# A hybrid encoder layer on eight cores: another order of the first tiles, packed value products for both branches, and low halves made on GpSimd in the last products

## The chip, the cores and the metric

The kernel runs on the eight NeuronCores of one Trainium2 chip. All cores run the same program; each makes 64 of the 512 tokens of the output and needs all 512 for keys and values. No core waits for another. The metric is device time in microseconds of the slowest core: 705.97 us is the median of three runs (705.77 to 708.28).

Five engines of a core work from queues of their own: TensorE (PE; PEld is its weight load), VectorE (DVE), ScalarE (ACT), GpSimd (POOL) and SyncE (SP), which here only issues DMAs. Semaphores order them.

## What is computed

One layer with 512 tokens of width 2048, all in float32:

```python
h = rms(x, norm_g)
u = h @ w_in          # hq hi hf_fwd hf_bwd hgate | nq nk nv ngate | m_a m_b
oa = rms(hgrn2_bidir(hq, hi, hf_fwd, hf_bwd), hgrn_onorm)   # 8 heads, gated recurrence, both directions
ya = (oa * silu(hgate)) @ w_branch_a
ob = neighbourhood_attention(rms(nq), rms(nk), nv, na_rpb)  # 8 heads, 8 x 16 window on an 8 x 64 grid
yb = (ob * silu(ngate)) @ w_branch_b
x  = x + (sigmoid(m_a) * ya + sigmoid(m_b) * yb) @ w_out
x  = x + (p @ w_ple) * sigmoid(rms(x, ple_norm) @ w_ple_gate)
```

## The kernel before

**Split products.** A float32 product is made from two fp32r halves of each operand: high is the rounded copy, low is what is left. TensorE multiplies high by high, high by low and low by high. ScalarE makes a high half (`split_hi`, L480), VectorE the low one (`split_lo`, L707) as raw minus high.

**Units.** The work is a list of 340 units (`PLAN`), each with one weight block of 128 x 1024 (512 KB) or, for an `x` unit, 128 x 512 of the tokens. All engines walk this list in the same order. SP loads unit after unit into ten raw buffers (`RAW`) and, later, into eleven spare ones and four that hold the first weights of branch B early (`EARLY`); a load waits until the unit that used the buffer before is multiplied. High halves lie in a ring of six (`HIGH`), so a high half waits for the sixth split unit before it. The low half is written in place of the raw block.

The units come in this order:

- Head tiles: per head four units `z` (main direction with 512 tokens, other direction with 256, each in two halves of eight contraction pieces) and two `key` units (512 tokens). Between them stand the side units `own` of eight groups (HQ, NQ, HG, NG, MA, MA1, MB, MB1): this core's 64 tokens, high and low half side by side as 128 stationary columns (`own_hl`), times a 128 x 1024 weight block, four matmuls of 512 columns (L1110, L1111). A head tile has 24 matmuls (L1128 to L1130).
- First mixing stage (HGRN2, b = 0): 16 `x` units (L1146 to L1148) that mix the tokens by the core's attention matrix, each followed by a `val` unit with the value weights (L1159). Two PLE groups of two units stand among them.
- Second mixing stage (neighbourhood attention, b = 1): again 16 `x` and 16 `val` units, there with separate matmuls for the high and the low half (L1164, L1165).
- The last four products: A, A1, B, B1 (eight units each), OUT, OUT1, GATE, GATE1 (16 units each). Here some units are not split but multiplied plainly in float32 (`plain_unit`, L1117): positions 1 and 5 of eight in A and B, 1, 3 and 6 of eight in OUT and GATE, 32 of the 96 units.

**What is written beside the units.** A head's chain (gates, scans, decays, pair products, scores, softmax) is spread over the positions of the list by the table `AT`: an entry says behind how many units an engine does that step. GpSimd only makes the distances of a head's decays (`distances`, L440, six operations of 128 x 128 with two SBUF operands) and issues small DMAs. After a group, ScalarE copies the upper 64 partitions of its two PSUM banks (`copy_low`, L494) and VectorE adds the lower ones (`add_low`, L720).

**The beginning.** x comes in eight pieces of 512 KB. For each of 16 contraction pieces ScalarE makes the high half (L615) and the square (L620), VectorE the low half (L740) and the sum of two squares (L964), and TensorE sums the squares over the partitions with ones (`sum_squares`, L1236, eight times). The first two units are the two halves of one head tile and wait for each piece. The 64 own tokens are scaled by their norm, split once more and kept (`own_f`, `own_hl`, L966, L762, L637, L764) before the first side group.

The few lines that matter most:

```python
PLAIN = [unit[0] == "own" and unit[1] >= G_A and unit[2] % 8 in ((1, 3, 6) if unit[1] >= G_OUT else (1, 5)) for unit in PLAN]
# TensorE, unit u
if PLAIN[u]:
    pe.wait_ge(raw_ready[RAW_BUF[u]], 16 * RAW_USE[u])
else:
    pe.wait_ge(s["lo_done"], ORDER[u])
# VectorE, behind the first units
for u in range(STARTED, N_UNITS):
    if not PLAIN[u]:
        split_lo(u)
```

## Time and profile before

| | us |
|---|---|
| median of three runs | 705.97 |
| profiled execution, its own time | 712.93 |
| span of its slowest core (core 2) | 711.4 |
| span of core 5 | 705.3 |
| TensorE busy, core 2 | 655.6 (92%) |
| VectorE busy | 554.4 (78%) |
| ScalarE busy | 467.9 (66%) |
| GpSimd busy | 53.2 (7%) |
| DMA, hardware queue | 76.2% of 16 engines, 174.11 MB |

TensorE's share is an average: matmuls overlap and their ends are modelled, so a busy TensorE can still lose time between two matmuls. How long a unit takes is better read from the distance between the starts of its first matmul and the next unit's. The stages of the list are found by the first and last start of a line: L1128 (head tiles) begins at 13.4 us on core 5, L1159 (first values) at 432.7, L1165 (second values) ends at 552.7, and L1117 (plain units) at 693.1. A row of stretches has, behind the stretch and its length, the busy time of PE, PEld, DVE, ACT and POOL with the number of instructions, the granted TensorE clock, the mean busy share of the 16 DMA engines and the rate. Times in the rows below are microseconds from the span's start of the core named.

### The profile page before, as it was taken

Reading aid. Unit: us, or ns where it says so; the run is one execution under the profiler, and the core shown is the slowest. Engines: PE = TensorE matmul, PEld = TensorE weight load, DVE = VectorE, ACT = ScalarE, POOL = GpSimd, SP = SyncE. Lnnn points to the kernel's source line nnn. Section 1 sums busy time; section 2 is a strip of 40 time slices with the busy share of each in tenths; the row PEclk is TensorE's granted clock in tenths of the full one; section 3 lists DMA queues with packets and bytes.
Section 4 is the critical chain, followed back from the end, with each engine's and each line's share of the span. In section 5 each row is a group of like instructions: output and inputs, shape, how many; then the busy total and the mean of one; then the engine's idle time right before and its main releaser. Section 6 shows DMA issues by size and latency. Waiting matters only on the chain.

```text
span 711.4 us, 11002 instructions; the slowest of 8 cores (700.0 to 711.4 us)
## 1 busy us (share of the span) xinstructions
PE 655.6 (92%) x3316; PEld 492.3 (69%) x3316; DVE 554.4 (78%) x674; ACT 467.9 (66%) x590; POOL 53.2 (7%) x75
## 2 busy tenths in 40 slices
PE   2899899799999999999999998998999998999983
PEld 1587668587787787877878767887999644444431
DVE  3787899779978989789887688787966788757843
ACT  4868768658876777686766567667646674636641
POOL 1001000402002020030010200000000000000000
PEclk9999999999999999999999999999958999999997
DMA  8958999865786876986958458899957999999920
GB/s 227 328 179 231 301 329 299 244 195 178 220 291 206 269 239 210 281 275 202 321 164 297 161 162 272 278 227 335 358 192 221 326 338 327 313 326 337 340 82 22
DMA packets 52809, 179.69 MB, mean 253 GB/s; under 512 B 6080, under 2 KB 6080, under 8 KB 52688
## 3 DMA queue, kind: packets, MB, share of 16 engines
q1 hardware_dynamic: 51280, 174.11, 76.2%
q0 software_dynamic: 1472, 4.88, 2.9%
q8 instruction: 28, 0.46, 0.3%
q14 instruction: 29, 0.24, 0.1%
HBM read 177.40 MB, written 1.57 MB: 252 GB/s over the span
## 4 chain that ended last, share of the span: by engine, by line
PE 73%; DVE 9%; ACT 7%; issue 7%; POOL 2%; DMA 1%; ACTq 0%; DVEq 0%; SPq 0%; POOLq 0%
PE ps L1110 12%; PE ps L1111 10%; PE ps L1128 9%; PE ps L1129 9%; PE ps L1130 9%; PE ps L1117 7%; ACT w_hl L480 4%; DVE w_hl L707 3%; PE ps L1146 3%; PE ps L1147 3%; PE ps L1148 3%; POOL lev_k L440 2%; PE ps L1159 2%; PE ps L1165 2%; PE ps L1164 2%
## 5 line engine op out<-in xcount | busy, mean ns | idle before, releaser
L707 DVE TENSOR_TENSOR w_hl<-w_raw,w_hl 128x1024 fp32r<-128x1024 f32 (+1 forms) x252 | 288.2, 1176 | 17.9 <-ACT w_hl L480 17.4
L480 ACT ACTIVATE w_hl<-w_raw 128x1024 fp32r<-128x1024 f32 (+1 forms) x252 | 245.8, 1013 | 35.3 <-DMA w_raw<-weights 18.8
L1128 PE MATMUL ps<-h_hl,w_hl 128*128 128x512 f32 (+1 forms) x384 | 141.1, 367 | 17.0 <-DVE w_hl L707 16.8
L1129 PE MATMUL ps<-h_hl,w_hl 128*128 128x512 f32 (+1 forms) x384 | 136.6, 356 | 0.0
L1130 PE MATMUL ps<-h_hl,w_hl 128*128 128x512 f32 (+1 forms) x384 | 136.5, 356 | 0.0
L1110 PE MATMUL ps<-w_hl,own_hl 128*128 128x512 f32 x256 | 103.7, 405 | 8.5 <-DVE w_hl L707 6.3
L1111 PE MATMUL ps<-w_hl,own_hl 128*128 128x512 f32 x256 | 100.4, 392 | 0.0
L1128 PEld LDWEIGHTS ps<-h_hl,w_hl 128*128 128x128 f32 x384 | 73.0, 190 | 33.2 <-issue 23.2
L1129 PEld LDWEIGHTS ps<-h_hl,w_hl 128*128 128x128 f32 x384 | 73.0, 190 | 12.2 <-issue 2.2
L1130 PEld LDWEIGHTS ps<-h_hl,w_hl 128*128 128x128 f32 x384 | 72.9, 190 | 10.3
L1110 PEld LDWEIGHTS ps<-w_hl,own_hl 128*128 128x128 f32 x256 | 48.1, 188 | 24.0 <-issue 14.0
L707 DVE TENSOR_TENSOR spare_low<-spare,w_hl 128x1024 fp32r<-128x1024 f32 (+1 forms) x53 | 57.6, 1105 | 7.0 <-ACT w_hl L480 7.0
L440 POOL TENSOR_TENSOR lev_k<-cum_w 128x128 f32<-128x128 f32 x48 | 40.4, 872 | 200.1 <-DVE cum_o L796 200.1
L1111 PEld LDWEIGHTS ps<-w_hl,own_hl 128*128 128x128 f32 x256 | 48.2, 188 | 8.6
L480 ACT ACTIVATE w_hl<-spare 128x1024 fp32r<-128x1024 f32 (+1 forms) x53 | 49.5, 959 | 5.7 <-PE ps L1111 5.7
L494 ACT ACTIVATE g_tmp<-ps 64x512 f32<-64x512 f32 x38 | 20.5, 589 | 41.4 <-PE ps L1111 39.1
L579 ACT ACTIVATE mix_hl<-ps,vec 128x512 fp32r<-128x512 f32 x32 | 22.0, 686 | 34.0 <-PE ps L1148 33.8
L720 DVE TENSOR_TENSOR g_sum<-ps,g_tmp 64x512 f32<-64x512 f32 x34 | 21.7, 677 | 28.9 <-ACT g_tmp L494 28.6
L1164 PE MATMUL ps<-w_hl,mix_hl 128*128 128x128 f32 x128 | 33.2, 296 | 3.6 <-DVE mix_hl L904 3.5
L904 DVE SCALAR_TENSOR_TENSOR mix_hl<-ps,vec,mix_hl 128x512 fp32r<-128x512 f32 x32 | 23.9, 746 | 14.9 <-ACT mix_hl L579 14.8
L1164 PEld LDWEIGHTS ps<-w_hl,mix_hl 128*128 128x128 f32 x128 | 27.9, 218 | 4.2 <-issue 4.1
L1146 PE MATMUL ps<-att_h_hl,w_hl 128*128 128x512 f32 x64 | 25.3, 395 | 0.0
(218 smaller groups left out, 986.0 us busy)
## 6 DMA issues: line engine op xcount, KB each, us to landing
w_raw<-weights SPq DMA_DIRECT2D x247, 512.0 KB, 6.7
spare<-weights SPq DMA_DIRECT2D x57, 512.0 KB, 9.4
x_in<-x_feat SPq DMA_DIRECT2D x8, 512.0 KB, 13.2
w_raw<-x_tok SPq DMA_DIRECT2D x13, 256.0 KB, 5.0
early<-weights SPq DMA_DIRECT2D x4, 512.0 KB, 6.6
spare<-x_col SPq DMA_DIRECT2D x8, 256.0 KB, 9.7
w_raw<-x_col SPq DMA_DIRECT2D x8, 256.0 KB, 10.3
both<-bias POOLq DMA_DIRECT2D x8, 128.0 KB, 3.7
```

The costliest lines, as they stand in the source:

```text
L440: last = GT(o, v, ref.to_broadcast([P, 2, n, 2 * half]), ALU.subtract)
L480: A(high(u), raw(u), ACT.Copy).then_inc(s["hi_done"], 1)
L707: TT(low(u), raw(u), high(u).bitcast(F32), ALU.subtract).then_inc(s["lo_done"], 1)
L904: STT(mix_hl[:, k % 2, :, 1, :], turned(MIX_BANK[k % 2]), norm_col(k), mix_hl[:, k % 2, :, 0, :].bitcast(F32), ALU.mult, ALU.subtract).the ...
L1110: MM(o, side, hi(u, halves(c)), start=first, stop=False)
L1111: mm = MM(o, side, lo(u, halves(c)), start=False, stop=last)
L1117: mm = MM(ps[0:OWN, BANKS[g][c], :], side, raw(u)[:, halves(c)], start=False, stop=last)
L1128: MM(out_ps, hi(u, c), h_hl[:, kk, 0, tok], start=kk == 0, stop=False)
L1129: MM(out_ps, hi(u, c), h_hl[:, kk, 1, tok], start=False, stop=False)
L1130: mm = MM(out_ps, lo(u, c), h_hl[:, kk, 0, tok], start=False, stop=kk == KT - 1)
L1146: MM(o, hi(u, c), high, start=t == 0, stop=False, skip_group_check=True)
L1164: MM(o, mix_hl[:, k % 2, h], hi(u, c), start=k == 0 and h % 4 == 0, stop=False, skip_group_check=True)
```

## The change

- **Order at the start.** The first units are the first halves of three tiles (main, other, key of head 0) and then their second halves. x comes in two pieces of 256 KB and seven of 512 KB; six units are loaded and split among them at written places (`LOAD_BEHIND`, `SPLIT_BEHIND`). Squares are made later and added by fours; four sums on TensorE, at places of the third to fifth unit, in another bank.
- **Own tokens.** `own_f` and `own_hl` go. The low halves of h are stored with their blocks of 64 tokens in reverse order, so that the own tokens' high half and low half lie next to each other in `h_hl`, and the side groups take them from there. The norm factor is put on when a group is summed: ScalarE's copy has a scale, VectorE's sum is a `scalar_tensor_tensor`.
- **Values.** The second branch's values are made like the first's: one matmul of 256 columns for high and low half, into the same four banks, and summed like the first's. Its first unit waits for the first branch's sums (`val_added`).
- **PLE.** The first PLE group stands at x(0, 11) alone; the second behind x(1, 0).
- **Buffers.** 12 raw buffers, nine spare ones; `val` units use raw buffers alone. SP waits for the last MB1 unit before the first early weight.
- **The table of places.** `AT`, the counts of side units between tiles and the places of the values', merge and residual steps are other numbers.
- **The last products.** One unit in eight is plain (position 5). Of the split units behind the second values every third, apart from the last three units, has its low half made by GpSimd.
- **GpSimd's queue** walks the units and does its steps at places instead of one after the other.

The core of the diff:

```diff
-RAW, HIGH = 10, 6
-STARTED = 4
-SPARE = (2, 4, 2, 3)
-OWN_FIRST = (0, 0, 0, 0, 3, 2, 7, 7, 11, 2)
-OWN_NEXT = (3, 4, 2, 3, 1, 3)
+RAW, HIGH = 12, 6
+SPARE = (4, 2, 3)
+START_TILES = [("z", 0, 0, 0), ("z", 0, 1, 0), ("key", 0, 0), ("z", 0, 0, 1), ("z", 0, 1, 1), ("key", 0, 1)]
+STARTED = len(START_TILES)
+X_PIECES = [(0, 1), (1, 2)] + [(k, k + 2) for k in range(2, KT, 2)]
+LOAD_BEHIND = (0, 2, 4, 7, 7, 8)
+SPLIT_BEHIND = (0, 3, 7, 12, 13, 14)
+SQUARED_BEHIND = (2, 3, 3, 6, 7, 9, 9, 9, 14, 14, 14, 15, 15, 15, 15, 15)
+SUMS_BEHIND = {(2, 3): 0, (3, 0): 1, (3, 6): 2, (4, 0): 3}
+OWN_FIRST = (0, 0, 0, 0, 1, 5, 10, 7, 7, 2)
+OWN_NEXT = (3, 3, 3, 1, 3, 3)
...
-PLAIN = [unit[0] == "own" and unit[1] >= G_A and unit[2] % 8 in ((1, 3, 6) if unit[1] >= G_OUT else (1, 5)) for unit in PLAN]
+PLAIN = [unit[0] == "own" and unit[1] >= G_A and 0 < unit[2] < (H if unit[1] < G_OUT else KT) - 1 and unit[2] % 8 in (PLAIN_AB if unit[1] < G_OUT else PLAIN_OUT if unit[1] < G_GATE else PLAIN_GATE)
+         for unit in PLAN]
...
+BY_POOL = [not PLAIN[u] and LAST[G_ON] < u < N_UNITS - 3 and ORDER[u] % 3 == 1 for u in range(N_UNITS)]
+POOL_ORDER = np.cumsum(BY_POOL).tolist()
+VECTOR_ORDER = np.cumsum([not p and not b for p, b in zip(PLAIN, BY_POOL)]).tolist()
...
-                            sp.wait_ge(s["unit_done"], K1[H - 1] + 1)
+                            sp.wait_ge(s["unit_done"], LAST[G_MB1] + 1)
...
+            def split_lo(u):
+                pool.wait_ge(s["hi_done"], ORDER[u])
+                GT(low(u), raw(u), high(u).bitcast(F32), ALU.subtract).then_inc(s["pool_lo_done"], 1)
...
-                    TT(dst[:, halves(c)], ps[0:OWN, BANKS[g][c], :], g_tmp[:, halves(c)], ALU.add).then_inc(s["summed"], 1)
+                    if g < G_PLE:
+                        STT(dst[:, halves(c)], ps[0:OWN, BANKS[g][c], :], rstd_own[:, :], g_tmp[:, halves(c)], ALU.mult,
+                            ALU.add).then_inc(s["summed"], 1)
...
-                r = rstd[:, OTHERS:S].rearrange("p (a t) -> p a t", a=1).to_broadcast([P, KT, OWN])
-                TT(own_f[:, :, :], own_f[:, :, :], r, ALU.mult).then_inc(s["own_normed"], 1)
-                dve.wait_ge(s["own_hi"], 1)
-                TT(own_hl[:, :, 1, :], own_f[:, :, :], own_hl[:, :, 0, :].bitcast(F32), ALU.subtract).then_inc(s["own_lo"], 1)
...
-                        o = ps[:, BANKS[G_ON][h // 4], (h % 4) * P:(h % 4 + 1) * P]
-                        MM(o, mix_hl[:, k % 2, h], hi(u, c), start=k == 0 and h % 4 == 0, stop=False, skip_group_check=True)
-                        mm = MM(o, mix_hl[:, k % 2, h], lo(u, c), start=False, stop=k == KT - 1 and h % 4 == 3, skip_group_check=True)
+                    if b and k == 0 and h % 2 == 0:
+                        pe.wait_ge(s["val_added"], h + 2)
+                    o = ps[:, VALUE_BANKS[h // 2], (h % 2) * 2 * P:(h % 2 + 1) * 2 * P].rearrange("p (n c) -> p n c", c=P)
...
                 if PLAIN[u]:
                     pe.wait_ge(raw_ready[RAW_BUF[u]], 16 * RAW_USE[u])
+                elif BY_POOL[u]:
+                    pe.wait_ge(s["pool_lo_done"], POOL_ORDER[u])
                 else:
-                    pe.wait_ge(s["lo_done"], ORDER[u])
+                    pe.wait_ge(s["lo_done"], VECTOR_ORDER[u])
```

## Rows read from the trace of the kernel before

**Rows 1.** Spans and mean granted TensorE clock of cores.
```profile
core 2: 711.4 us, clock 0.975
...
core 5: 705.3 us, clock 0.982
```

**Rows 2.** Stretches of core 5: length, busy us by engine, clock, DMA share, GB/s.
```profile
0.00:52.90 52.90, 36.32 (x149) 26.23 (x150) 33.54 (x53) 34.64 (x51) 3.01 (x9) 1.00 0.76 236
52.90:159.50 106.60, 98.13 (x522) 77.25 (x521) 90.23 (x109) 77.39 (x89) 12.29 (x13) 0.97 0.84 268
159.50:311.00 151.50, 150.31 (x811) 122.21 (x812) 130.17 (x162) 112.45 (x134) 18.74 (x26) 1.00 0.79 242
...
413.90:423.50 9.60, 8.35 (x64) 6.03 (x64) 8.66 (x11) 6.91 (x9) 0.00 (x0) 1.00 0.61 204
...
494.20:552.90 58.70, 54.99 (x458) 54.03 (x457) 49.30 (x64) 38.65 (x58) 0.00 (x0) 0.97 0.95 300
552.90:601.10 48.20, 43.65 (x145) 21.80 (x144) 38.57 (x38) 29.25 (x36) 0.00 (x0) 0.96 1.00 326
601.10:646.90 45.80, 45.01 (x145) 21.02 (x146) 31.85 (x32) 23.51 (x28) 0.00 (x0) 1.00 1.00 329
646.90:694.90 48.00, 45.70 (x136) 20.20 (x134) 29.60 (x32) 25.09 (x31) 1.08 (x2) 0.96 0.63 197
```

**Rows 3.** TensorE lines, core 5, first 52.9 us: busy, mean ns, idle before.
```profile
L1128 PE MATMUL ps<-h_hl,w_hl 128*128 128x512 f32 x25 | 14.2, 566 | 13.4 <-DVE w_hl L707 13.4
...
L1236 PE MATMUL ps<-x_sq,ones 128*128 128x512 f32 x16 | 9.4, 673 | 3.2 <-DVE w_hl L707 1.6 <-DVE h_hl L740 1.4 <-issue 0.2
```

**Rows 4.** The chain that ended last, core 2: start, length, engine, line.
```profile
465.95 0.95 PE ps L1159 x8
...
620.83 1.86 PE ps L1117 x4
623.84 1.86 PE ps L1117 x4
```

**Rows 5.** ScalarE lines of core 5, first 40 us.
```profile
L615 ACT ACTIVATE h_hl<-x_in,vec 128x512 fp32r<-128x512 f32 x16 | 11.4, 710 | 2.6 <-DMA x_in<-x_feat 2.6
L620 ACT ACTIVATE x_sq<-x_in 128x512 f32<-128x512 f32 x16 | 9.9, 618 | 2.5 <-PE ps L1236 2.5
L480 ACT ACTIVATE w_hl<-w_raw 128x1024 fp32r<-128x1024 f32 x5 | 5.2, 1043 | 0.0
```

**Rows 6.** VectorE lines of core 5, second mixing stage, 494.2 to 552.9 us.
```profile
L904 DVE SCALAR_TENSOR_TENSOR mix_hl<-ps,vec,mix_hl 128x512 fp32r<-128x512 f32 x16 | 11.9, 745 | 4.1 <-ACT mix_hl L579 4.1
...
L731 DVE TENSOR_TENSOR g_sum<-ps,g_tmp 64x256 f32<-64x256 f32 x4 | 1.6, 408 | 0.9 <-ACT part L508 0.9
```

**Rows 7.** VectorE lines of core 5, last four products, 553 to 695 us.
```profile
L707 DVE TENSOR_TENSOR spare_low<-spare,w_hl 128x1024 fp32r<-128x1024 f32 x33 | 39.3, 1216 | 4.7 <-ACT w_hl L480 4.7
...
L720 DVE TENSOR_TENSOR g_sum<-ps,g_tmp 64x512 f32<-64x512 f32 x16 | 10.2, 676 | 20.3 <-ACT g_tmp L494 20.2
```

**Rows 8.** TensorE in order of time, core 5: a second-branch value unit, first matmul and next unit's.
```profile
545.73 0.22 PE L1164 MATMUL ps<-w_hl,mix_hl 128*128 128x128 f32 x1
...
547.47 0.33 PE L1146 MATMUL ps<-att_n_hl,w_hl 128*128 128x256 f32 x1
```

**Rows 9.** TensorE's waits, core 5, 494 to 553 us: total, times, longest.
```profile
PE ps L1164 <- DVE mix_hl L904: 3.5, 3, 2.4
```

**Rows 10.** GpSimd in order of time, core 2, a head with VectorE idle.
```profile
60.68 2.20 POOL L440 TENSOR_TENSOR lev_k<-cum_w 128x128 f32<-128x128 f32 x6 [13.86 <-DVE cum_o L796]
```

**Rows 11.** GpSimd and VectorE in order of time, core 2, 128.4 to 131.8 us.
```profile
128.35 3.59 POOL L440 TENSOR_TENSOR lev_k<-cum_w 128x128 f32<-128x128 f32 x1
...
129.32 2.34 DVE L707 TENSOR_TENSOR w_hl<-w_raw,w_hl 128x1024 fp32r<-128x1024 f32 x2
```

**Rows 12.** GpSimd and VectorE in order of time, core 2, 216.5 to 216.7 us.
```profile
216.37 0.44 POOL L440 TENSOR_TENSOR lev_k<-cum_w 128x128 f32<-128x128 f32 x1
...
216.48 1.42 DVE L707 TENSOR_TENSOR w_hl<-w_raw,w_hl 128x1024 fp32r<-128x1024 f32 x1
```

More of the change, by code:

```diff
@@ L104, in unit_plan @@
                 plan.append(("val", b, k - 1))
-            if b == 0 and k in (7, 11):
-                own(G_PLE + (k == 11), 0, PT)
+            if b == 0 and k == 11:
+                own(G_PLE, 0, PT)
+            if b and k == 0:
+                own(G_PLE1, 0, PT)
         plan.append(("val", b, KT - 1))
@@ new lines @@
+    turn_prob=after(ATT, 10, h1=12, h7=14), place_soft=after(ATT, 17, h0=14, h1=14, h7=20),
+)
+OWN_AT = dict(copy_low=[LAST[g] + (3, 3, 4)[min(g, 2)] for g in range(G_PLE)], add_low=[LAST[g] + (2, 3, 3)[min(g, 2)] for g in range(G_PLE)])
+BIAS_FIRST, MERGE_LOAD = STARTED + 2, POS["x", 1, 2]
+PLAIN_AB = (5,)
+PLAIN_OUT = (5,)
+PLAIN_GATE = (5,)
+PLAIN = [unit[0] == "own" and unit[1] >= G_A and 0 < unit[2] < (H if unit[1] < G_OUT else KT) - 1 and unit[2] % 8 in (PLAIN_AB if unit[1] < G_OUT else PLAIN_OUT if unit[1] < G_GATE else PLAIN_GATE)
+         for unit in PLAN]
@@ L177, in raw_plan @@
                 free[RAW + b] = SPARE_FROM[n]
-        usable = [b for b in free if b < RAW] if PLAN[u][:2] == ("val", 0) else free
+        usable = [b for b in free if b < RAW] if PLAN[u][0] == "val" else free
         b = min(usable, key=lambda b: (free[b], b))
@@ L251, in build_program @@
             rstd = sb("rstd", [P, S], F32, projecting)
-            with ExitStack() as start:
-                own_f = sb("own_f", [P, KT, OWN], F32, start)
             q_t = sb("q_t", [P, H, OWN], F32, projecting)
@@ L293, in build_program @@
             x_in = sb("x_in", [P, KT, S], F32, start)
+            x_sq_b = sb("x_sq_b", [P, 4, S], F32, start)
         with ExitStack() as heads:
@@ L337, in build_program @@
         raw_ready = [sem(f"raw_ready{n}") for n in range(RAW + sum(SPARE) + len(EARLY))]
-        x_ready = [sem(f"x_ready{n}") for n in range(KT // 2)]
+        x_ready = [sem(f"x_ready{n}") for n in range(len(X_PIECES))]
         A = nc.scalar.activation
@@ L366, in width, with squares, of_tiles, h_low_tiles @@
             return 4 * P if PLAN[u][0] == "x" else GW
+        def squares(k):
+            return (x_sq_a, x_sq_b)[k // 4 % 2][:, k % 4, :]
+        def of_tiles(v):
+            return v.rearrange("p (b t) -> p b t", t=OWN)
+        def h_low_tiles(k):
+            return of_tiles(h_hl[:, k, 1, :])[:, ::-1, :]
         def halves(c):
@@ L975, in _ @@
             for u in range(STARTED, N_UNITS):
-                if not PLAIN[u]:
+                if not PLAIN[u] and not BY_POOL[u]:
                     split_lo(u)
@@ L1051, in _ @@
-                for pair in range(4):
-                    if u == LAST[G_OH] + 4 + pair:
-                        add_low_oh(pair)
-                if u == LAST[G_OH] + 8:
-                    sum_oh()
-                if u == LAST[G_OH] + 10:
+                    if u == LAST[(G_PLE, G_PLE1)[n]] + 3:
+                        add_low((G_PLE, G_PLE1)[n], ple_w[:, GW * n:GW * n + GW])
+                for b in range(2):
+                    for pair in range(4):
+                        if u == LAST[(G_OH, G_ON)[b]] + COPY_VALUES[b] + (pair if b else 0):
+                            add_low_values(b, pair)
+                    if u == LAST[(G_OH, G_ON)[b]] + SUM_VALUES[b]:
+                        sum_values(b)
@@ L1235, in sum_squares @@
                 pe.wait_ge(s["sq_added"], n + 1)
-                MM(ps[:, 0, :], ones[:, :], x_sq[:, 2 * n % 4, :], start=n == 0, stop=n == KT // 2 - 1).then_inc(s["sq_summed"], 1)
+                MM(ps[:, SCORE_BANK, :], ones[:, :], squares(4 * n), start=n == 0, stop=n == KT // 4 - 1).then_inc(s["sq_summed"], 1)
             def turn_rstd():
```

329 lines of the change are left out of this document (174 added, 155 removed).

## Prediction

> **What bounds the kernel now.** I read the cores first, then busy time by stage, then the chain of waits, then single lines and instructions where a step needed a duration. The profiled execution took 712.93 us: 711.4 us of span on core 2 and 1.5 us around it. Core 2 has a lower granted clock than core 5, whose span is 705.3 us [rows 1]; core 5 plus the same 1.5 us is 706.8 us, and the median of the runs is 705.97. So the sum is made on core 5 and put at the median by taking 0.8 us off.
>
> In the stages of core 5 [rows 2] the reader is to see that TensorE is nearly always occupied from 159.5 us on, that DMA is full (share 1.00) only from 552.9 to 646.9, and that VectorE is the next fullest engine: 90.23 of 106.6 us while the first heads are made, 49.30 of 58.7 us in the second mixing stage. Four places can give time: the ramp (0 to 52.9), the first heads (52.9 to 159.5), the second mixing stage (494.2 to 552.9), and the last four products (552.9 to 694.9, 142.0 us). The 10.4 us behind them (gate and store) are not changed.
>
> **Ramp.** The first matmul starts at 13.4 us [rows 3]. Eight matmuls of 256 columns take 0.95 us [rows 4], so one takes 0.12 and one of 512 columns 0.23; a tile half of 24 matmuls is 5.44 us with 512 tokens and 2.86 with 256, a side unit of four 0.92. By 52.9 us TensorE has done three of the first, two of the second and three side units: 24.8 us. So 52.9 - 13.4 - 24.8 = 14.7 us are stalls and the sums of squares. The eight sums of squares are 9.4 us busy with 3.2 us of waiting before them [rows 3]; less their overlap with the tiles I count 6. The rest is the first two tiles waiting piece by piece on ScalarE, which does 16 conversions of 0.71 us and 16 squares of 0.62 us in step with them [rows 5]. After the change the three first-half tiles (5.44 + 2.86 + 5.44 = 13.7 us of matmuls) need only pieces 0 to 7, so TensorE works while 8 to 15 come; the sums fall from eight to four (3 us less); the own-token copy, its scaling, its high and low halves (three VectorE passes and a ScalarE one of 128x1024, each about 1.2 us) leave the way of the first side group. Against it: VectorE adds 12 squares of 512 instead of 8 (2.7 us more against 3.6 less) and two more tiles are split early. The gain is at most those 14.7 us less the 3 us of sums that stay, 11.7; at least -2, if the late squares hold the fourth and fifth tile. I take 7, because the conversion of piece 15 can't come much earlier than now (DMA and 16 conversions set it), while the 13.7 us of tiles now lie beside it.
>
> **First heads and the steady heads.** New places of the chain's steps, 12 raw buffers for 10, and rstd applied where the side groups are summed (VectorE's sum gets a scalar multiply, 0.75 us like the three-operand row [rows 6] for 0.68 [rows 7]: 16 sums, 1 us in all, beside matmuls). VectorE is 85% busy there, so a finished ramp is partly paid back: the side units follow at VectorE's 1.15 us a split, not at TensorE's 0.92. I take 3 us gained in 52.9 to 159.5, with bounds 8 gained and 4 lost, and nothing from there to 423.5 (TensorE is busy for 150.31 of the next 151.5 us [rows 2]). SP now holds the first early weight, and all loads behind it in its queue, until the last MB1 unit instead of the last key tile: the stretch 413.9 to 423.5, 9.6 us, with DMA share 0.61 now [rows 2]. The four or five units that have landed ahead cover it; uncovered it costs 0 to 4 us. I take 0.
>
> **Mixing stages.** A value unit of the second branch is 16 matmuls of 128 columns, 547.47 - 545.73 = 1.74 us [rows 8]; of the first, eight of 256 columns, 0.95 us [rows 4]. Packed like the first: 16 x 0.79 = 12.6 us less on TensorE. But VectorE is busy 49.30 us in this stage and gets the two moved PLE units (two splits, two sums: 3.7 us): 53 us. So VectorE becomes the bound and the stage goes from 58.7 to about 53, 5.5 us gained (bounds 1 and 12). The first mixing stage loses the two PLE units, 1.9 us. A wait is added: the second branch's sums use the same PSUM banks, so its first value unit waits for eight sums of the first branch (8 x 0.41 us on VectorE [rows 6], behind ScalarE copies of the same size: about 5 us from the end of the first branch). Behind it TensorE's whole queue stands; ahead of it lie two x units and the PLE units, 4.8 us. With the first mix_hl behind the sums it costs about 2 us, as the waits for mix_hl there do now (3.5 us in all, the longest 2.4 [rows 9]); net 0, bounds -1 and 3.
>
> Up to 552.9 that is 7 + 3 + 1.9 + 5.5 = 17.4 us.
>
> **The last four products.** 96 units. Now 32 are plain and 64 split. From the chain, a plain and a split unit take 623.84 - 620.83 = 3.01 us [rows 4]; with 0.92 for the split one, a plain one costs TensorE 2.09. Now 64 x 0.92 + 32 x 2.09 = 125.8 us; after it, 84 split and 12 plain, 102.4, with 40 transposes some 105. DMA: from 552.9 on the three stretches move 48.2 x 326 + 45.8 x 329 + 48.0 x 197 GB/s = 40.2 MB, at 328 GB/s 123 us; with the last unit's halves and product 127. So neither asks for 142 any more.
>
> What does is the two engines that make the low halves. Of 84 split units GpSimd gets 27 (every third, not the last three), VectorE 57. GpSimd and VectorE did not run side by side in this trace: six GpSimd operations of 128 elements took 2.20 us alone [rows 10], while one that met VectorE operations with two SBUF operands took 3.59 us and ended when they did: the two splits that started at 129.32 ended at 131.66, it at 131.94 [rows 11]. The other way round a split that met one was 1.42 us instead of 1.22 [rows 12]. So I count their times as a sum. VectorE: 57 x 1.15 (two in 2.34 [rows 11], each 1.22 alone [rows 7]) = 65.6 us. Its other work: 38.57 + 31.85 + 29.60 = 100.0 us [rows 2], less 64 x 1.15 = 73.6: 26, of which 10.2 are sums that read PSUM [rows 7] and can lie beside GpSimd; 16 remain, and 1.4 for the second branch's added sums. GpSimd: a split is 1024 elements. Below: 8 x 0.25 (what [rows 11] shows behind VectorE's end, 0.28) = 2.0; above: 8 x 0.44 (the operation of [rows 12]) = 3.5, if nothing of an operation is fixed. I take 2.2, near the lower end, as the six alone take 0.37 each and a part of that is start-up: 27 x 2.2 = 59.4. Sum 65.6 + 17.4 + 59.4 = 142.4 us; hand-overs, and GpSimd waiting until VectorE pauses while TensorE needs its unit in order (high halves run only six ahead), I put at 6: 148. That is 6 us more than now, and ScalarE's 84 high halves of 1.04 us [rows 5], 87 us, lie beside it.
>
> The Trainium skill (GPSIMD Engine Reference, 3.1 Elementwise, side-by-side cycle accounting) gives 4497 ns for a two-input fp32 operation of 2048 elements; by that an estimate for 1024 is about 2.3 us and the sum 2.7 us longer. No row here shows that size. The Trainium skill (SBUF, State Buffer; Who interferes with whom) says that such a pair excludes each other for a whole instruction, against a gain from GpSimd here; the 3.59 us row agrees for 128 elements.
>
> **Sum.** 706.8 - 17.4 + 6 = 695.4; at the median's level 694.6. I forecast 694.5 us.
>
> **Rivals.**
> First, GpSimd's work hides: it finds the port free while VectorE waits on ScalarE (4.7 us for one group of splits) and on group ends (20.3 us before the sums) [rows 7], or shares it. Then DMA sets the stage, 127 us: 694.5 - 21 = 673. For it: those 25 us of pauses. Against: the row of 3.59.
>
> Second, slower: a GpSimd split costs 3.0 us, as eight pieces of 0.37 would. 27 x 3.0 = 81, stage 170: 694.5 + 22 = 716. It decides from the price at which the gain of 17.4 is eaten: stage 159.4, so 159.4 - 6 - 83.0 = 70.4, or 2.6 us a split. For it: pieces of 0.37 that show no fixed part, and an output rounded to fp32r, which no GpSimd row has. Against: 0.28 behind VectorE's end.
>
> Third, the upstream gain is lost: the ramp hands its 7 us to a VectorE 85% full and the packed values wait for VectorE all the same. Then only 3 to 8 of 17.4 stay: 704 to 709, say 707. For it: VectorE's fill [rows 2]. Against: three passes are removed from it.
>
> Fourth, TensorE, used for 105 of 148 us in the last stage, is granted the half clock there more often. Now the clock is 0.96 in two of its stretches [rows 2]. Each 3 us of it costs under 1.5 us; it stays in the forecast's range.
>
> **How the numbers follow.** Forecast 0.50 (its own range 687 to 702), GpSimd hidden 0.20 (667 to 687), GpSimd dear 0.16 (709 to 722), upstream lost 0.14 (702 to 711; a third each faster, same, slower). A measurement here tells 0.5% from nothing, 702.4 and 709.5. Faster 0.50 + 0.20 + 0.04 = 0.74, same 0.07, slower 0.19. The range 672 to 713 leaves out about 0.05 below and 0.11 above.
>
> **What would show it.** In the trace after: GpSimd's split operations with a median far over 2.2 us and VectorE's splits next to them over 1.22, the wait of TensorE's first matmul of a unit on GpSimd's low halves, DMA share below 0.95 in the last stage: the port. GpSimd's operations at 2.2 and VectorE's at 1.22, with TensorE waiting on DMA: the first rival. The value units at 0.95 with TensorE waiting on VectorE's mix_hl: the mixing step. The last tile of the first head ending near 49 us: the ramp. Wrong I am if the last four products take under 135 or over 160 us.

## The result, and the profile after

The changed kernel takes 747.13 us (742.99 to 751.45, four runs) and the kernel before 707.12 in the same series: 1.0547 times as long, 95% interval 1.0485 to 1.0608. 694.5 had been forecast. The profiled execution took 751.45 us. Ratios, here and below, leave disturbed runs out; medians are over all runs.

Two things stand beside each other in the spans (core, span, mean granted clock):

```profile
core 2: 749.9 us, clock 0.906
...
core 5: 723.3 us, clock 0.950
core 6: 746.5 us, clock 0.906
```

Core 5 is 18.0 us over [rows 1], core 2 another 26.6. By the end of each stage's last unit, core 5 (core 2 in the last column):

| stage | before, core 5 | after, core 5 | after, core 2 |
|---|---|---|---|
| up to the first mixing stage | 423.5 | 419.9 | 440.2 |
| first mixing stage | 70.7 | 67.8 | 70.2 |
| second mixing stage | 58.7 | 53.4 | 55.9 |
| A, A1, B, B1 | 48.2 | 56.8 | 59.0 |
| OUT, OUT1 | 45.8 | 53.5 | 53.1 |
| GATE, GATE1 | 48.0 | 61.4 | 61.0 |
| gate and store | 10.4 | 10.5 | 10.5 |

So on core 5 the front gives 11.8 us and the last four products take 171.7 instead of 142.0, and the rest 0.1 more: 706.8 - 11.8 + 29.7 + 0.1 = 724.8, which is core 5's span of 723.3 and the 1.5 around it. The same four stages of core 5 as rows (columns as in [rows 2], which they answer):

```profile
487.70:541.10 53.40, 43.95 (x337) 42.06 (x337) 52.17 (x69) 43.16 (x64) 2.38 (x1) 0.97 0.94 309
541.10:597.90 56.80, 42.94 (x145) 26.35 (x144) 48.24 (x43) 34.74 (x46) 31.56 (x10) 0.88 0.93 314
597.90:651.40 53.50, 41.01 (x145) 24.97 (x143) 45.04 (x25) 28.57 (x32) 27.82 (x9) 0.87 0.92 309
651.40:712.80 61.40, 42.39 (x137) 25.43 (x136) 45.34 (x33) 33.60 (x40) 23.31 (x10) 0.83 0.39 124
```

In the last three rows no engine is full: VectorE is busy 138.6 of 171.7 us (100.0 before, with 102 instructions then and 101 now), TensorE 126.3, and DMA is at 0.39 in the last. The clock is 0.83 to 0.88, where it was 0.96 to 1.00.

What the two low-half engines did there (lines of core 5, 541.1 to 712.8 us: count, busy, mean ns, idle before; GpSimd, then VectorE):

```profile
L489 POOL TENSOR_TENSOR spare_low<-spare,w_hl 128x1024 fp32r<-128x1024 f32 x13 | 40.1, 3091 | 109.7 <-ACT w_hl L531 109.7
L489 POOL TENSOR_TENSOR w_hl<-w_raw,w_hl 128x1024 fp32r<-128x1024 f32 x12 | 34.8, 2899 | 45.5 <-ACT w_hl L531 34.6 <-DVE x L1017 10.9
...
L764 DVE TENSOR_TENSOR w_hl<-w_raw,w_hl 128x1024 fp32r<-128x1024 f32 x34 | 65.9, 1969 | 7.5 <-ACT w_hl L531 7.5
L764 DVE TENSOR_TENSOR spare_low<-spare,w_hl 128x1024 fp32r<-128x1024 f32 x19 | 30.8, 1628 | 9.1 <-ACT w_hl L531 9.1
...
L986 DVE TENSOR_TENSOR g_sum<-g_sum,part 64x1024 f32<-64x1024 f32 x2 | 6.4, 3186 | 0.2
```

VectorE's split means 1.63 and 1.97 us instead of 1.22 [rows 7], and an operation that is no split (L986) 3.19, where it takes 1.22 in a kernel without GpSimd's low halves (e7_no_pool_places). In order of time one sees them take turns:

```profile
637.07 2.35 POOL L489 TENSOR_TENSOR spare_low<-spare,w_hl 128x1024 fp32r<-128x1024 f32 x1 [7.18 <-ACT w_hl L531]
639.91 2.81 POOL L489 TENSOR_TENSOR spare_low<-spare,w_hl 128x1024 fp32r<-128x1024 f32 x1 [0.48 <-ACT w_hl L531]
...
637.66 2.85 DVE L999 TENSOR_TENSOR x<-x,g_sum 64x1024 f32<-64x1024 f32 x1
640.44 4.50 DVE L764 TENSOR_TENSOR w_hl<-w_raw,w_hl 128x1024 fp32r<-128x1024 f32 x2
```

GpSimd starts at 637.07 and is done at 639.42; VectorE's L999, 1.22 us long when it is undisturbed, starts while it runs and ends at 640.51, 1.09 us behind it: it had waited. GpSimd's next operation, started at 639.91, waits in turn and ends at 642.72; two splits need 4.50 for 2.34. And TensorE waits mostly at the ends of groups (line, what it waits for, total, times, longest):

```profile
PE ps L1173 <- DVE w_hl L764: 12.6, 9, 4.3
PE ps L1228 <- DVE g_sum L986: 8.2, 2, 4.8
PE ps L1173 <- POOL w_hl L489: 6.2, 2, 5.3
PE ps L1228 <- DVE x L999: 6.1, 1, 6.1
PE ps L1173 <- DVE x_hl L1008: 5.9, 1, 5.9
```

The second thing is a stretch of lower clock that core 2 has and core 5 has not. Core 2 first, then core 5, over the same 161.5 us:

```profile
145.70:307.20 161.50, 161.50 (x768) 132.25 (x767) 122.58 (x154) 104.73 (x124) 8.18 (x21) 0.81 0.68 210
...
145.70:307.20 161.50, 161.50 (x865) 132.31 (x864) 136.65 (x174) 118.07 (x143) 10.91 (x28) 1.00 0.80 245
```

TensorE is full on both; at 0.81 (between its two levels of 1.2 and 2.4 GHz) core 2 starts 768 matmuls while core 5 starts 865. Cores 2, 3, 6 and 7 have it in this execution.

### The profile page after: what moved, and what is told of

It is laid out like the page before. It is cut to its first block, busy times and chain, and to the rows that moved or that the text cites. A ratio compares the mean times of both kernels' runs of the same rounds, so it can differ in the third digit from the quotient of the medians.

```text
span 749.9 us, 10851 instructions; the slowest of 8 cores (723.3 to 749.9 us)
## 1 busy us (share of the span) xinstructions
PE 651.9 (87%) x3181; PEld 511.2 (68%) x3181; DVE 593.2 (79%) x677; ACT 489.0 (65%) x613; POOL 132.4 (18%) x102
## 4 chain that ended last, share of the span: by engine, by line
PE 68%; DVE 10%; ACT 7%; issue 6%; POOL 4%; DMA 2%; ACTq 0%; SPq 0%; DVEq 0%; POOLq 0%
PE ps L1173 11%; PE ps L1174 10%; PE ps L1189 10%; PE ps L1190 9%; PE ps L1191 9%; ACT w_hl L531 5%; PE ps L1221 4%; DVE w_hl L764 4%; POOL lev_k L480 3%; PE ps L1208 2%; PE ps L1209 2%; PE ps L1210 2%; PE ps L1180 2%; POOL w_hl L489 1%; DMA x_in<-x_feat 1%
## 5 line engine op out<-in xcount | busy, mean ns | idle before, releaser
L764 DVE TENSOR_TENSOR w_hl<-w_raw,w_hl 128x1024 fp32r<-128x1024 f32 (+1 forms) x268 | 334.1, 1277 | 47.8 <-ACT w_hl L531 47.0
L531 ACT ACTIVATE w_hl<-w_raw 128x1024 fp32r<-128x1024 f32 (+1 forms) x280 | 275.1, 1017 | 78.0 <-PE ps L1191 42.2
L1189 PE MATMUL ps<-h_hl,w_hl 128*128 128x512 f32 (+1 forms) x384 | 145.5, 379 | 14.5 <-DVE w_hl L764 12.1
L1190 PE MATMUL ps<-h_hl,w_hl 128*128 128x512 f32 (+1 forms) x384 | 142.7, 372 | 0.0
L1191 PE MATMUL ps<-h_hl,w_hl 128*128 128x512 f32 (+1 forms) x384 | 142.5, 371 | 0.0
L1173 PE MATMUL ps<-w_hl,h_hl 128*128 128x512 f32 x256 | 108.0, 422 | 4.8 <-DVE w_hl L764 4.6
L1174 PE MATMUL ps<-w_hl,h_hl 128*128 128x512 f32 x256 | 105.1, 411 | 0.0
L1173 PEld LDWEIGHTS ps<-w_hl,h_hl 128*128 128x128 f32 x256 | 51.5, 201 | 17.7 <-issue 6.7
L1174 PEld LDWEIGHTS ps<-w_hl,h_hl 128*128 128x128 f32 x256 | 51.8, 202 | 9.4
L489 POOL TENSOR_TENSOR spare_low<-spare,w_hl 128x1024 fp32r<-128x1024 f32 x13 | 38.1, 2936 | 112.8 <-ACT w_hl L531 112.8
L489 POOL TENSOR_TENSOR w_hl<-w_raw,w_hl 128x1024 fp32r<-128x1024 f32 x12 | 39.9, 3328 | 46.5 <-ACT w_hl L531 35.8
L1221 PE MATMUL ps<-w_hl,mix_hl 128*128 128x256 f32 x256 | 38.5, 296 | 10.7 <-DVE mix_hl L969 10.7
L764 DVE TENSOR_TENSOR spare_low<-spare,w_hl 128x1024 fp32r<-128x1024 f32 (+1 forms) x31 | 37.7, 1225 | 9.0 <-ACT w_hl L531 9.0
L1173 PE MATMUL ps<-w_hl,x_hl 128*128 128x512 f32 x56 | 26.0, 465 | 19.4 <-POOL w_hl L489 6.9
```

What stands on the lines that cost most here:

```text
L489: GT(low(u), raw(u), high(u).bitcast(F32), ALU.subtract).then_inc(s["pool_lo_done"], 1)
L531: A(high(u), raw(u), ACT.Copy).then_inc(s["hi_done"], 1)
L764: TT(low(u), raw(u), high(u).bitcast(F32), ALU.subtract).then_inc(s["lo_done"], 1)
L1173: MM(o, side, hi(u, halves(c)), start=first, stop=False)
L1174: mm = MM(o, side, lo(u, halves(c)), start=False, stop=last)
L1189: MM(out_ps, hi(u, c), h_hl[:, kk, 0, tok], start=kk == 0, stop=False)
```

## Experiments

Of the kernels below, the first four ran on a chip on which every kernel, the one before too (732.26 us), had mean clocks of mostly 0.88 to 0.94, so their times are compared only with each other; on the others the kernel before took 706.4 to 707.4. "Stage" is the time of the last four products on core 5, unless said.

**The changed kernel without GpSimd's low halves (e1_no_pool).**

```diff
-BY_POOL = [not PLAIN[u] and LAST[G_ON] < u < N_UNITS - 3 and ORDER[u] % 3 == 1 for u in range(N_UNITS)]
+BY_POOL = [False] * N_UNITS
```

> The changed kernel with all low halves of the last products on VectorE; one unit in eight stays plain. Theory 'GpSimd': the last four products are long (171.7 us on core 5, before 142.1) because a unit whose low half GpSimd makes comes late and everything behind it stands; without GpSimd VectorE has 84 x 1.15 + 27 = 124 us of work and DMA 127, so the stage takes 125 to 142 us and the time falls by 30 to 45 us to 702 to 717 (the long stretch of granted clock 0.81 that begins near 146 us stays). Rival 'plain units': the loss is that 20 plain units became split ones; then the stage stays above 160 us and the time at 735 or more.

741.22 us, stage 153.9 (150.4 to 152.6 on the other cores). That is nearer to the first theory's 142 than to the 171.7 with GpSimd, and below the rival's 160, but it lies in neither range: some 8 to 12 us are not explained by the first theory. On this chip the time can't be set beside 747.

**The kernel before with the last edit alone (e2_before_both) and with the plain units alone (e4_before_plain8).**

```diff
-PLAIN = [unit[0] == "own" and unit[1] >= G_A and unit[2] % 8 in ((1, 3, 6) if unit[1] >= G_OUT else (1, 5)) for unit in PLAN]
+PLAIN = [unit[0] == "own" and unit[1] >= G_A and unit[2] % 8 == 5 for unit in PLAN]
```

That is the whole edit of the second; the first also has `BY_POOL`, GpSimd's `split_lo` and TensorE's two waits as in the changed kernel.

> The kernel before with only the edit of the last products: one unit in eight plain and every third split unit's low half on GpSimd; the beginning, the values and the table of places are those of before. Both theories: the last four products go from 142 to about 170 us, the time from 707 to 730 to 740. What it tells apart is the clock: if the stretch of 0.81 near 146 us on half the cores belongs to the redesign of the beginning, no core shows it here (mean clocks 0.95 to 0.98); if it belongs to the last products or to the chip's condition, cores at 0.91 are seen here too and the time is 745 or more.

> The kernel before with one edit: one unit in eight plain instead of a third, VectorE making all low halves. Theory 'GpSimd': VectorE 124 us, DMA 127, so the last four products take 125 to 142 us and the time is 690 to 708. Rival 'plain units': the stage takes over 160 us, the time is 725 or more.

766.19 and 735.08 us, 732.26 for the kernel before beside them. These two differ in GpSimd alone: 31.1 us. The plain units alone cost 2.8. On the eight cores the stage takes 174.8 to 180.0 us with GpSimd and 143.5 to 148.6 without. On core 5, first with GpSimd (174.8 us), then without (146.6):

```profile
574.20:633.80 59.60, 42.05 (x144) 25.60 (x143) 41.95 (x33) 33.20 (x40) 33.93 (x10) 0.86 0.79 265
633.80:693.90 60.10, 42.68 (x144) 24.89 (x144) 46.29 (x30) 30.79 (x36) 30.45 (x9) 0.86 0.86 284
693.90:749.00 55.10, 42.05 (x136) 25.07 (x136) 43.76 (x32) 32.08 (x39) 22.73 (x10) 0.88 0.41 132
...
575.30:626.30 51.00, 41.46 (x145) 24.92 (x143) 43.21 (x42) 33.01 (x40) 0.00 (x0) 0.90 0.93 307
626.30:674.10 47.80, 42.37 (x144) 26.55 (x144) 40.07 (x39) 30.65 (x36) 0.00 (x0) 0.84 0.92 307
674.10:721.90 47.80, 39.82 (x136) 24.18 (x136) 37.97 (x40) 31.75 (x39) 1.08 (x2) 0.93 0.63 204
```

VectorE is busy 132.0 us with GpSimd's help and 121.3 without it: 27 splits taken from it (27 x 1.21 = 33 us) left it with 11 us more. The rival that the plain units are to blame falls, though the stage stays above the 142 us that the first theory allowed.

**The redesign ahead, the last products as before (e5_upstream).**

```diff
-PLAIN_AB = (5,)
-PLAIN_OUT = (5,)
-PLAIN_GATE = (5,)
+PLAIN_AB = (1, 5)
+PLAIN_OUT = (1, 3, 6)
+PLAIN_GATE = (1, 3, 6)
```

`BY_POOL` is empty here, as in e1_no_pool.

> The changed kernel with the last products as before: units 1 and 5 of eight (A, B) and 1, 3, 6 of eight (OUT, GATE) plain, no GpSimd. Everything ahead of them is the redesign. Core 5 had 11.8 us of gain there. If the 0.81 stretch near 146 us comes with the redesign of the beginning, half the cores or more show a mean clock near 0.91 and the time is 706 to 718 (17 us of loss on those against 12 of gain); if the stretch comes with the last products, all cores are at 0.96 or more and the time is 693 to 698.

744.87 us, 12.6 over the kernel before: neither expectation. On this chip the kernel before has the low clock too, so the question of its cause stays open here. But the stage is 154.6 us on core 2 with the old units and no GpSimd, and its trace names a reason: GATE's first unit waits 5.9 us for `x_hl`, since ScalarE copies the second half of OUT (654.38) before it makes the high half of the first (658.43).

```profile
654.38 1.08 ACT L547 ACTIVATE g_tmp<-ps 64x512 f32<-64x512 f32 x2 [10.85 <-PE ps L1174]
655.36 1.05 ACT L531 ACTIVATE w_hl<-w_raw 128x1024 fp32r<-128x1024 f32 x1
658.43 0.63 ACT L654 ACTIVATE x_hl<-x_t 128x512 fp32r<-128x512 f32 x1 [2.02 <-DVE x_t L1006]
```

The copy waits 10.85 us for TensorE to finish OUT, and all that is late behind it in ScalarE's queue is what TensorE needs next: both run dry. The new place numbers put the copy one unit ahead.

**The old places of merge and residual: in the changed kernel (e6_after_places), without GpSimd (e7_no_pool_places), with the old plain units and no GpSimd (e8_upstream_places).**

```diff
-MERGE_AT = (4, 4, 5, 11)
-RESIDUAL_AT = (2, 3, 3, 11, 12)
+MERGE_AT = (3, 3, 7, 10)
+RESIDUAL_AT = (3, 3, 7, 10, 13)
```

> The changed kernel with the places of merge and residual as before: behind the end of a group 3, 3, 7, 10 units and 3, 3, 7, 10, 13, for 4, 4, 5, 11 and 2, 3, 3, 11, 12. Theory: in the changed kernel ScalarE copies the second half of OUT (place 2 behind its end) ahead of the high half of the residual's first half (place 11 behind its own end, which is one unit later), so GATE's first unit waits for TensorE itself to run dry: 7.9 us from unit to unit instead of 0.9, and TensorE's transposes at place 3 wait 3.5 us for VectorE. With the old places both go: 8 to 14 us less than the changed kernel. Rival: the wait only moves to the next low half of GpSimd: less than 3 us.

> Without GpSimd's low halves, one unit in eight plain, and the places of merge and residual as before. By the theory of the places it is 8 to 14 us under the 741 of the kernel without GpSimd alone (for a chip on which the kernel before takes 732): 727 to 733. By the rival it stays at 738 or more.

> The redesign ahead of the last products, in them the plain units of before, no GpSimd, and the places of merge and residual as before. By the theory of the places the last products come back from 157 us to about 143 and the time to some 4 to 8 us under the kernel before (what the front gains under the lower granted clock); by the rival it stays 10 us above the kernel before.

With GpSimd nothing is won: 746.09 us (1.0549, 1.0498 to 1.0601), stage 174.2; GATE is 6.3 us shorter and OUT 6.8 longer, so the rival is right there. Without it, 723.90 us in the median and 1.0096 (1.0007 to 1.0184), stage 149.4; with the old plain units 715.10 and 1.0020 (0.9926 to 1.0113), stage 143.9 as expected, and the wait for `x_hl` is gone; the time does not come below the kernel before, which the theory had expected. With the new places the stages were 153.9 and 154.6, 4.5 and 10.7 us longer. Those two ran on the other chip, so only the 5.9 us that TensorE waited for `x_hl` is seen to be the order's. With GpSimd's low halves the old order gains nothing. Stages of e7_no_pool_places, then of e8_upstream_places:

```profile
547.90:601.50 53.60, 43.01 (x145) 25.74 (x143) 45.44 (x50) 33.44 (x45) 0.00 (x0) 0.87 1.01 334
601.50:648.70 47.20, 41.34 (x145) 24.94 (x144) 40.09 (x39) 30.59 (x36) 0.00 (x0) 0.89 0.93 296
648.70:697.30 48.60, 40.30 (x136) 23.80 (x136) 37.98 (x40) 31.76 (x39) 1.08 (x2) 0.89 0.63 212
...
556.10:606.50 50.40, 43.36 (x144) 22.22 (x143) 41.02 (x46) 29.44 (x41) 0.00 (x0) 0.97 1.01 331
606.50:652.30 45.80, 44.99 (x145) 20.97 (x146) 31.83 (x32) 23.51 (x28) 0.00 (x0) 1.00 1.00 330
652.30:700.00 47.70, 45.45 (x137) 20.46 (x135) 29.65 (x32) 25.09 (x31) 1.08 (x2) 0.96 0.71 229
```

The first three rows are the ones the prediction needed: without GpSimd VectorE is busy for 123.5 us and DMA is full for a third of the time, and yet the stage takes 149.4, 25.9 more than VectorE's work. The waits of VectorE add up to about 21 us, in pieces of 3.5 us or less, at the ends of groups and behind high halves; the two largest are:

```profile
DVE y_hl L991 <- ACT y_hl L650: 5.7, 2, 3.5
DVE g_sum L781 <- ACT g_tmp L547: 3.2, 3, 1.9
```

On core 5 the stage is longest: the other cores take 142.1 to 149.3 with the same 123.4 to 123.6 us of VectorE. Core 1, the fastest, has a clock of 0.93 to 0.96 in the stage, where core 5 has 0.87 to 0.89, and DMA at 1.00 for 94.6 of its 142.1 us. So the rest beyond VectorE's work is 18.7 to 25.9 us, and the lower clock and DMA may have a part in it; no run separates them from the chain through the group ends.

**GpSimd's operations for nobody (e10_idle_pool).** The kernel e1_no_pool, and at the same 27 points GpSimd subtracts one constant from another into a tile that nothing reads.

```diff
+                if IDLE_POOL[u]:
+                    pool.wait_ge(s["hi_done"], ORDER[u])
...
+                    GT(idle_low[:, :, :], many[0], many[1], ALU.subtract).then_inc(s["idle_done"], 1)
```

> All low halves of the last products on VectorE (one unit in eight plain), and GpSimd, at the same 27 points at which it made its low halves, runs a subtraction of 128 x 1024 with two SBUF operands whose result nobody reads or waits for; it takes no work off VectorE. Theory 'port': GpSimd's operations hold VectorE up, so the last four products grow by about 27 x 2.3 = 60 us over the 154 of the kernel without GpSimd, or at least past the changed kernel's 172, less what falls into VectorE's pauses (some 25 us): 190 or more. Rival 'order': GpSimd's operations fall into VectorE's pauses and only the wait of TensorE and of the ring of high halves for a late low half costs; then nobody waits here, and the stage stays within 8 us of the kernel without GpSimd.

770.03 us; stage 195.9, against 153.9 and 149.4 with VectorE doing the same work alone. This is the decisive run: no other engine waits for these operations, and still the stage grows by 42 us. Its stages (first three rows), GpSimd's line and VectorE's two longest:

```profile
547.10:610.30 63.20, 45.72 (x144) 27.74 (x143) 61.90 (x52) 34.96 (x46) 37.88 (x10) 0.81 0.84 279
610.30:671.30 61.00, 46.98 (x144) 28.41 (x144) 56.27 (x36) 28.89 (x32) 25.40 (x9) 0.75 0.85 275
671.30:743.00 71.70, 48.24 (x136) 28.88 (x136) 55.52 (x41) 33.70 (x40) 24.90 (x10) 0.69 0.34 106
...
L500 POOL TENSOR_TENSOR idle_low<-ident,ones 128x1024 fp32r<-128x1024 f32 x27 | 89.5, 3314 | 174.2 <-ACT w_hl L537 173.4
...
L770 DVE TENSOR_TENSOR w_hl<-w_raw,w_hl 128x1024 fp32r<-128x1024 f32 x46 | 74.1, 1639 | 6.8 <-ACT w_hl L537 6.8
L770 DVE TENSOR_TENSOR spare_low<-spare,w_hl 128x1024 fp32r<-128x1024 f32 x32 | 57.1, 1803 | 4.4 <-ACT w_hl L537 4.4
```

VectorE is busy 173.7 us for work that takes 123.5 alone: each of GpSimd's 27 operations holds it up by 1.86 us. The clock has no part in that: a split takes VectorE 1.21 us at 0.87 to 0.89 (e7_no_pool_places) and 1.22 at 0.96 to 1.00 [rows 7]. Work given to GpSimd takes 1.21 from VectorE. The theory of the order as the only cost falls. How much of the 42 us is the clock of 0.69 to 0.81 that TensorE has here, the run does not tell.

**The distances of the first two heads (e11_late_levels, e14_before_late_levels).** In the changed kernel two of TensorE's waits before 159.5 us (4.3 and 3.8 us) follow ScalarE's waits for GpSimd's distances. GpSimd and VectorE of the changed kernel, core 5, in order of time:

```profile
58.29 12.12 POOL L480 TENSOR_TENSOR lev_k<-cum_w 128x128 f32<-128x128 f32 x6 [13.74 <-DVE cum_o L861]
121.18 9.49 POOL L480 TENSOR_TENSOR lev_k<-cum_w 128x128 f32<-128x128 f32 x6 [50.76 <-DVE cum_o L861]
...
58.07 10.27 DVE L764 TENSOR_TENSOR w_hl<-w_raw,w_hl 128x1024 fp32r<-128x1024 f32 x9
73.34 1.23 DVE L764 TENSOR_TENSOR w_hl<-w_raw,w_hl 128x1024 fp32r<-128x1024 f32 x1 [4.99 <-ACT w_hl L531]
```

Nine splits run back to back to 68.34; GpSimd's six operations, 2.20 us by themselves [rows 10], end at 70.41, 2.07 behind the last split. The first of the six, by itself, shows why:

```profile
58.29 10.32 POOL L480 TENSOR_TENSOR lev_k<-cum_w 128x128 f32<-128x128 f32 x1 [13.74 <-DVE cum_o L861]
```

It ends at 68.61, 0.27 us behind the last split, and the other five follow: none of them got in between. ScalarE stands until then (its row in the list of waits), and VectorE afterwards for ScalarE's next high half.

```profile
ACT lev_k L596 <- POOL lev_k L480: 8.3, 2, 4.3
```

The first edit puts the steps that need the distances later in e8_upstream_places, the second does so for head 1 in the kernel before (parts of lines are shown; the first edit also moves head 1's pair sums and folding three units later and its placing two):

```diff
-inner_decays=after(O1, 11, h0=17, h1=13, h7=9)
-level_sides=after(PAIR, -1), inner=after(PAIR, -1, h0=0, h7=1)
+inner_decays=after(O1, 11, h0=23, h1=15, h7=9)
+level_sides=after(PAIR, -1, h1=2), inner=after(PAIR, -1, h0=0, h1=3, h7=1)
...
-inner_decays=after(O1, 12, h0=11, h7=9)
-level_sides=after(PAIR, -1, h1=-2), inner=after(PAIR, -1, h0=0, h1=0, h7=0)
+inner_decays=after(O1, 12, h0=11, h1=15, h7=9)
+level_sides=after(PAIR, -1, h1=1), inner=after(PAIR, -1, h0=0, h1=2, h7=0)
```

> The redesign ahead of the last products with plain units and places there as before and no GpSimd low halves (the kernel e8_upstream_places), and ScalarE's step on the distances of heads 0 and 1 six and two units later, the pair products of head 1 four units later. Theory 'port in the first heads': GpSimd's six distance operations take 12.1 and 9.5 us there (2.2 alone) since VectorE splits back to back; ScalarE waits 4.3 and 4.0 us for them in order and TensorE runs dry at 68 and 130 us. With the steps later ScalarE makes high halves instead: 5 to 9 us less up to 159 us (the second main stretch begins before 103 us on most cores, now 108.5), 698 to 712 in all. Rival: VectorE's own fill sets these units, then less than 2 us. On the clock: each stretch of 0.81 began 4 to 9 us behind the end of one of the two half clock stretches these stalls cause (near 73 and 134 us); if the stalls bring it, with them gone all cores stay at 0.965 or more and the time is near 695; if TensorE's unbroken work brings it, half the pairs still show it.

> The kernel before with one edit in its table: ScalarE's step on the distances of head 1 three units later, level products three and pair products two units later. In the kernel before GpSimd's six distance operations of head 1 take 9.5 us beside VectorE's splits (2.2 alone), ScalarE waits 3.9 us for them, VectorE 3.5, TensorE 3.5 and 2.2 of lost time behind. By the port theory 2 to 6 us go: 700.5 to 704.5 against 706.5. By the rival (VectorE's own fill sets these units) less than 1 us. The clock stays as before, since nothing ahead of 120 us is changed.

In the first the two waits are gone, but TensorE now waits 4.1 us for VectorE's `g_sum` (L960); between units 42 and 108 of the list core 1 needs 145.6 us for the 149.0 of e8_upstream_places' core 2, and ahead of them nothing is won: 3.4 of the 5 to 9 us, between theory and rival. All in all 712.24 us. In the second nothing is won, 709.63 us, 1.0009 (0.9974 to 1.0044), and the rival is right: VectorE goes on where it had waited, and GpSimd takes even longer. That the clock would stay as before did not come true (the table below). The distances on core 1 of the first, then core 5 of the second:

```profile
58.14 19.39 POOL L480 TENSOR_TENSOR lev_k<-cum_w 128x128 f32<-128x128 f32 x6 [13.75 <-DVE cum_o L861]
...
122.33 13.53 POOL L440 TENSOR_TENSOR lev_k<-cum_w 128x128 f32<-128x128 f32 x6 [60.55 <-DVE cum_o L796]
```

**Whose is the stretch at 0.81 (e13_old_start, e15_old_heads)?** e13_old_start is e11_late_levels with the halves of the first tile as units 0 and 1, and the sums of squares placed to match; e15_old_heads has the tiles' order, the side units between them and the table `AT` of the kernel before as well, so that of the redesign the own tokens, the squares by fours, the packed values and the buffers are left.

```diff
-START_TILES = [("z", 0, 0, 0), ("z", 0, 1, 0), ("key", 0, 0), ("z", 0, 0, 1), ("z", 0, 1, 1), ("key", 0, 1)]
+START_TILES = [("z", 0, 0, 0), ("z", 0, 0, 1), ("z", 0, 1, 0), ("key", 0, 0), ("z", 0, 1, 1), ("key", 0, 1)]
```

> The kernel e11_late_levels with the first tile's two halves as units 0 and 1 again (as before), so that TensorE waits in them for every piece of x; everything behind as there. It asks whether the faster beginning brings the 160 us stretch at 0.81. Theory 'beginning': TensorE's early start (20.0 us busy between 20 and 40 us there, 17.4 in the kernel before) brings it; here the cores stay at 0.965 or more in all runs, the first units lose 3 to 7 us and the time is 699 to 704. Rival: the stretch comes with what follows (GpSimd, VectorE and TensorE all busy from 60 to 95 us, or the half clock stretch near 82 us): then pairs of cores show 0.93 as in e11_late_levels and the time is 714 to 718.

> Of the redesign only the own tokens out of the shared halves, the squares by fours, the packed values of both branches with the moved PLE units and the buffers: order of the first tiles, side units between tiles, the table of places of the heads, and the places and plain units of the last products are those of the kernel before; no low halves on GpSimd. Theory 'table': the 0.81 stretch of 160 us comes with the new order of the heads' work, in which TensorE has fewer gaps from 55 to 150 us; with the old order it is as rare as in the kernel before, the two mixing stages keep their gain of 8 us, and the time is 697 to 702, below both kernels. Rival: it comes with the packed values or the squares, or with anything that makes the core busier: then pairs of cores at 0.93 stay and the time is 708 to 716.

720.48 us (1.0207, 1.0131 to 1.0283) and 706.94 (0.9988, 0.9963 to 1.0013). Runs in which a pair of cores (0 and 1, 2 and 3, ...) had a mean clock of 0.947 or less, among kernels with the old plain units, the old places and no GpSimd low halves:

| kernel | runs with such a pair | of |
|---|---|---|
| before, beside these kernels (four series) | 3 | 50 |
| e15_old_heads | 2 | 12 |
| e14_before_late_levels | 4 | 12 |
| e8_upstream_places | 3 | 4 |
| e11_late_levels | 5 | 6 |
| e13_old_start | 7 | 7 |

The old start does not take the stretch away: the theory of the beginning falls. The old order of the heads' work makes it rare, 2 of 12 for 7 of 7, as the theory of the table said. That edit holds the side units' places and the table together, so it is not shown which of the two counts; and e14_before_late_levels, with the old order and three entries for head 1 moved, has it in 4 of 12. Where it comes, the stretch lasts about 160 us, and in the executions profiled it began 4 to 8 us behind the end of a half-clock stretch near 75, 82, 90 or 134 us; why it is rare in the old order is not settled, as such half-clock stretches stand near 85 and 140 us in it too. And e15_old_heads does not get below the kernel before, though 697 to 702 had been expected: its mixing stages take 67.0 and 54.4 us on core 5 for 70.7 and 58.7 [rows 2], but A to B1 take 50.3 for 48.2 at full DMA (1.00), and the 0.91 and 0.93 of clock in the second mixing stage and behind it, for 0.97 and 0.96, go with it. In the runs that the ratio is made from, the eight cores' mean span is 700.9 us for 702.5, the slowest core's 705.4 for 706.1: half of what is gained does not reach the slowest core. In the one run of e11_late_levels in which no core had the stretch it took 700.32 us. No version is measurably below the kernel before.

## Why the prediction was wrong, step by step

The forecast's sum puts core 5 at 695.4 - 1.5 = 693.9 us of span. In the profiled execution core 5 took 723.3: 23.7 us of that difference lie in the last four products (171.7 for 148), 5.6 upstream (11.8 won of 17.4). The slowest core took another 26.6, for which the prediction has no step. Either of the two, 29.4 on core 5 or 26.6 behind it, would have put the time above the prediction's range of 672 to 713.

**The last four products, the step that failed.** The sum was 142.4 us for the two engines that share a port, and 6 for hand-overs. The prices were nearly right: a GpSimd split that comes first takes 2.35 us for 2.2, and the exclusion was as [rows 11] had shown it, in both directions. What was mis-sized is the 6. With no GpSimd in the stage, and VectorE busy 123.5 us, it takes 149.4 (e7_no_pool_places): 25.9 us (18.7 to 25.9 over the cores) that no sum of one engine's work holds. Put 142.4, the 27 x 0.15 = 4.1 that GpSimd's price was short, and 25.9 together and one has 172.4; 171.7 was measured. That it comes out so closely is partly luck: VectorE was held up for 138.6 - 123.5 + 27 x 1.21 = 47.8 us, not for all 63.5 of GpSimd's 27 x 2.35, and it stood idle for 33.1, not 25.9. Nor were the 25.9 to be read off the kernel before: the 20.3 us in front of the sums [rows 7] are not the same time, as in e7_no_pool_places only 4.7 us stand there.

From the 4497 ns for twice the elements in the Trainium skill (GPSIMD Engine Reference, 3.1 Elementwise, side-by-side cycle accounting) the prediction had an estimate of 2.3 us for that operation; the measured 2.35 agrees. The Trainium skill (SBUF — State Buffer, Who interferes with whom) says that a VectorE instruction with two SBUF inputs contends with a GpSimd instruction that reads SBUF; e10_idle_pool agrees, with 1.86 us of VectorE for each GpSimd operation.

**Price of the edit.** What the runs give is simple: an operation moved to GpSimd takes 1.21 us from VectorE and costs it more. The cost is 1.86 us in e10_idle_pool; where the low halves are really moved it is 1.77 in the changed kernel (47.8 / 27) and 1.61 in e2_before_both against e4_before_plain8 ((132.0 - 121.3 + 32.7) / 27). The second rival (a dear split, 170 us) came out at the right stage by a wrong reason. The first (hidden) falls.

**Ramp and first heads.** Ramp: 7 us forecast. By 52.9 us core 5 has done 29.3 us of units for 24.8, so 4.5. First heads: 3 more were forecast; at the 60th unit 3.8 are left of it all (155.7 for 159.5), so they cost about 1 instead. The prediction's own doubt (VectorE 85% full) was the right place, the mechanism was another: a VectorE that never pauses shuts GpSimd out, ScalarE waits for GpSimd in order, and TensorE runs dry (e11_late_levels, which eases it, won 3.4 us). It was to be read in the kernel before, in a row that the prediction did not look for, head 1's distances:

```profile
124.28 9.54 POOL L440 TENSOR_TENSOR lev_k<-cum_w 128x128 f32<-128x128 f32 x6 [60.91 <-DVE cum_o L796]
```

**Mixing stages.** Right: 5.5 us forecast and 5.3 measured in the second, which VectorE now bounds (busy 52.17 of 53.4; 53 forecast), 1.9 and 2.9 in the first.

**From 159.5 us on** no change was forecast up to 423.5. It is 2.5 us better to the 108th unit and 2.7 worse behind it; no run separates these two. Upstream, then, 11.8 of the 17.4.

**SP held for MB1.** Costed at nothing. SP does stand longer, 24.6 us at this wait on core 5 for 6.3 before, and the DMA share of the last 80 us ahead of the mixing stages is 0.55 for 0.71 (core 5). That this is the 2 us which A to B1 lose in e8_upstream_places and e15_old_heads at full DMA is argued, not shown.

**The clock, a term put at nothing.** The sum was made on core 5 and put at the median by taking 0.8 us off, as if the cores would stay alike. The stretch at 0.81 stands in no step. It costs a core 16.6 us up to unit 108 (165.7 us between units 42 and 108 on core 2, 149.1 on core 5) and 20.3 by the end of the front (440.2 for 419.9), and as the slowest of eight cores counts, it is in the time of each of the four runs, by the mean clock of their slowest cores, 0.906 to 0.910. What brings it is open, beyond that the new order of the heads' work goes with it. The fourth rival named the half clock in the last stage and priced it at next to nothing; there the clock went from 0.96 to 1.00 down to 0.83 to 0.88. In e7_no_pool_places core 1 at 0.93 to 0.96 took 7.3 us less for the stage than core 5 at 0.87 to 0.89, with the same work of VectorE, so it may be worth more than that; whether the stalls are its cause or the other way round is not shown.
